# Two prompt pairs between the sample's streams, casts as steps of the plan, and the output projection without a combined weight

### What is the reference?

```python
w_uk = w_ukv[..., :QK_NOPE]
w_uv = w_ukv[..., QK_NOPE:]
q_lat = jnp.einsum('bthn,rhn->bthr', q_nope, w_uk)
o_lat = mla_attend(q_lat, q_rope, ckv_all, krope_all, None)   # mla_prompt(...) for the prompt
o_mla = jnp.einsum('bthr,rhv->bthv', o_lat, w_uv).reshape(B, T, MLA_W)
mix = jnp.einsum('btc,cd->btd', jnp.concatenate([y_lru, o_mla], axis=-1), w_out)
x = x + rms_norm(mix, g_post_mix)
hid = jax.nn.relu(jnp.einsum('btd,df->btf', rms_norm(x, g_pre_mlp), w_up))
ff = jnp.einsum('btf,fd->btd', jnp.square(hid), w_down)
x = x + rms_norm(ff, g_post_mlp)
```

### What does the change do?

- Attention order: sample stream 0, pair 0, stream 1, pair 1, streams 2 and 3, pairs 2 to 15. The sample block is the third to be mixed (SAMPLE_AT = 2): feed-forward tile 0 is now pairs 0 and 1, tile 1 the sample block and pair 2.
- The sample has own buffers for olatT, oln and y_lruT; its queries lie in a stretch of KT and krT that the prompt fills later; keys of a cache quarter go to two places in turn instead of three.
- The 16 casts are steps (x) of the plan with a semaphore each; each pair of weight chunks of tile 0 waits for its own cast.
- W_comb is gone: a mix multiplies the latent output by W_uv (v_mm), VectorE copies it to omlaT, and 8 matmuls with w_out_bf for each half of the width follow. w_out comes through the staging tiles of w_in and is cast by VectorE, instead of in two casting transfers.
- PLAN is a new order throughout. In the first plan, feed-forward begins at attention step 112 and tile 0 ends at attention step 129, front step 138; in the new one these are steps 84, 130 and 138.

```diff
-NMIX = 14
-NCOMB = 17
+NMIX = 16
+NCOMB = 8
+NCAST = 16
+GROUPS = [("s", st) if kind == "s" else ("p", st) for kind, st in (("s", 0), ("p", 0), ("s", 1), ("p", 1), ("s", 2), ("s", 3), ("p", 2))]
+GROUPS += [("p", p) for p in range(3, NOWN)]
+SAMPLE_AT = 2
+MIX_OF = list(range(SAMPLE_AT)) + [SAMPLE] + list(range(SAMPLE_AT, NOWN))
+MIX_AT = {q: m for m, q in enumerate(MIX_OF)}
+def score_place(n):
+
+    return 16 + 8 * (n % 2)
+def attention_steps():
 
     out = [("k", 0, 0)]
-    for st in range(4):
+    for kind, g in GROUPS:
+        if kind == "p":
+            out += [("p", g, i) for i in range(4 * g + 6)]
+            continue
         for i in range(NSU):
-            out.append(("u", st, i))
-            n = 4 * st + i // 4 + 1
+            out.append(("u", g, i))
+            n = 4 * g + i // 4 + 1
             if i % 4 == 1 and n < 16:
                 out.append(("k", n // 4, n % 4))
...
-        "f": iter([(fg_sample, step) for step in SAMPLE_STEPS] + [(fg, (i, p)) for p in range(NOWN) for i in range(4 * p + 6)]),
+        "x": iter([(cast, (i,)) for i in range(NCAST)]),
+        "f": iter([(fg, step) for step in STEPS]),
...
+    t.qlatT_s = t.KT[:, 1024:2048].rearrange("p (h t) -> p h t", h=8)
+    t.qrT_s = t.krT[:, 1024:2048].rearrange("p (h t) -> p h t", h=8)
...
     def comb(i):
-
-        if i < 16:
-            if i == 0:
-                pe.wait_ge(s["d_wout"], 32)
-            if i >= 2:
-                pe.wait_ge(s["s_prodc_dve"], i // 2) if i % 2 == 0 else pe.wait_ge(s["s_prodc_act"], 16 + i // 2)
-            pe.matmul(bank[(F, O0 + 2)[i % 2]][:, :], t.uvT[:, i // 2, :], t.wo_mla[:, i // 2, i % 2 * 512:(i % 2 + 1) * 512],
-                      start=True, stop=True).then_inc(s["s_prod"], 1)
+        pass
...
+    def v_mm(m):
+
+        p = MIX_OF[m]
+        olatT = t.olatT_s if p == SAMPLE else t.olatT
+        if p == SAMPLE:
+            pe.wait_ge(s["s_olats"], 4)
+        else:
+            pe.wait_ge(s["s_olat"], p + 1)
+        take(0, "s_omla", m + 1)
+        take(1, "s_omla", m + 1)
+        for c in range(4):
+            ins = pe.matmul(t.mm[:, c * 256:(c + 1) * 256], t.W_uv[:, c, :], olatT[:, 2 * c:2 * c + 2, :].rearrange("p h t -> p (h t)"),
+                            start=True, stop=True)
+        ins.then_inc(s["s_vmm"], 1)
...
         for dh in range(2):
             mk, _ = take(dh, "s_mixn", m + 1)
             for ct in range(4):
-                pe.matmul(mk[:, :], t.y_lruT[m % 2][:, ct, :], t.w_out_lru[:, ct, dh * 512:(dh + 1) * 512], start=ct == 0, stop=False)
-            for h in range(8):
-                ins = pe.matmul(mk[:, :], t.olatT[:, h, :], t.W_comb[:, h, dh * 512:(dh + 1) * 512], start=False, stop=h == 7)
+                pe.matmul(mk[:, :], y_lruT[:, ct, :], t.w_out_bf[:, ct, dh * 512:(dh + 1) * 512], start=ct == 0, stop=False)
+            for c in range(4):
+                ins = pe.matmul(mk[:, :], t.omlaT[:, c, :], t.w_out_bf[:, 4 + c, dh * 512:(dh + 1) * 512], start=False, stop=c == 3)
             ins.then_inc(s["s_mix"], 1)
...
+    def omlaT_evict(m):
+
+        dve.wait_ge(s["s_vmm"], m + 1)
         dve.wait_ge(s["s_mix"], 2 * m)
-        dve.tensor_copy(t.olatT[:], bank_bf[M[0]][:, :].rearrange("p (h t) -> p h t", h=8)).then_inc(s["s_olat"], 1)
+        v = t.mm[:, :].rearrange("p (c h t) -> p c h t", c=4, h=2)
+        dve.tensor_copy(t.omlaT[0:64], v[0:64, :, 0, :])
+        dve.tensor_copy(t.omlaT[64:128], v[64:128, :, 1, :]).then_inc(s["s_omla"], 1)
...
     def cast(n):
 
-        pool.dma_start(out=t.wff_bf[2 * n:2 * n + 2], in_=t.w_ffn[2 * n:2 * n + 2]).then_inc(s["d_wup" if n < 8 else "d_wdn"], 16)
+        pool.dma_start(out=t.wff_bf[2 * n:2 * n + 2], in_=t.w_ffn[2 * n:2 * n + 2]).then_inc(s[f"d_cast{n}"], 16)
 
     def front(k, q):
-        if q in (1, 2) and k % 5 == 2 and k < 20:
-            cast(4 * q + 4 + k // 5)
+        pass
...
             if n + 3 < 16:
                 cache_load(n + 3)
-            if n % 2:
-                cast(n // 2)
...
+    def w_out_load(i):
+
+        if i < 2:
+            sp.wait_ge(s["s_win"], 7 + i)
+        else:
+            sp.wait_ge(s["s_wout"], i - 1)
+        sp.dma_start(out=t.stg_in[i % 2][:, 0:D], in_=w_out_v[i]).then_inc(s[f"d_stg{i % 2}"], 16)
...
-        if c == 0:
-            sp.wait_ge(s["d_wup"], 16 * 8)
-        if c == NUP:
-            sp.wait_ge(s["d_wdn"], 16 * 8)
+        if c < 32 and c % 2 == 0:
+            sp.wait_ge(s[f"d_cast{c // 2}"], 16)
```

More of the change, by code:

```diff
@@ L62, in quarter_place, with sample_blocks @@
     return 8 + 8 * (n % 3)
-def sample_blocks(st, i):
-    return [quarter_place(4 * st + i // 4) + 2 * (i % 4) + e for e in range(2)] if i < NSU - 1 else [NB]
-def sample_steps():
+def score_place(n):
+    return 16 + 8 * (n % 2)
+def sample_blocks(st, i, place):
+    return [place(4 * st + i // 4) + 2 * (i % 4) + e for e in range(2)] if i < NSU - 1 else [NB]
+def attention_steps():
     out = [("k", 0, 0)]
-    for st in range(4):
+    for kind, g in GROUPS:
+        if kind == "p":
+            out += [("p", g, i) for i in range(4 * g + 6)]
+            continue
@@ L86 @@
+_n = 0
+for _i, (_kind, _g) in enumerate(GROUPS):
+    FIRST[_kind, _g] = _n
+    _n += NSU if _kind == "s" else 4 * _g + 4
+    END[_kind, _g] = _n
+    PAIRS_BEFORE[_kind, _g] = sum(kind == "p" for kind, _ in GROUPS[:_i])
+    SAMPLES_BEFORE[_kind, _g] = sum(kind == "s" for kind, _ in GROUPS[:_i])
+UNITS = _n
 SUSE = {}
 SFREE = []
[L88 to L91, removed]
+for _t, _g, _i in STEPS:
+    if _t == "u" or _t == "p" and _i < 4 * _g + 4:
+        _u = FIRST["s" if _t == "u" else "p", _g] + _i
+        SUSE["u", _u] = len(SFREE)
+        SFREE.append(("s_P", _u + 1))
@@ L92 @@
     elif _t == "k":
-        SUSE["k", _st, _i] = len(SFREE)
-        SFREE.append(("s_ktc", 4 * _st + _i + 1))
-        SFREE.append(("s_krtc", 4 * _st + _i + 1))
+        SUSE["k", _g, _i] = len(SFREE)
+        SFREE.append(("s_ktc", 4 * _g + _i + 1))
+        SFREE.append(("s_krtc", 4 * _g + _i + 1))
     elif _t == "t":
[L97 to L101, removed]
@@ L132, with run_program @@
 )
-def run_program(start, comb, fg, fg_sample, front, lru, mix, ff):
+def run_program(start, comb, cast, fg, front, lru, mix, ff):
     start()
@@ L252, in declare @@
     t.w_in_bf = sb("w_in_bf", [128, 8, NIN], BF16)
-    t.w_out_lru = sb("w_out_lru", [128, 4, D], BF16)
-    t.W_comb = sb("W_comb", [128, 8, D], BF16)
+    t.w_out_bf = sb("w_out_bf", [128, 8, D], BF16)
     t.front_off.append(sb_ptr[0])
@@ L257, in declare @@
     t.W_qr = sb("W_qr", [128, 2, 8, 32], BF16)
+    t.W_uv = sb("W_uv", [128, 4, 128], BF16)
     t.Wa_bd = sb("Wa_bd", [128, 4, 128], BF16)
@@ L316, in declare @@
     t.olatT = sb("olatT", [128, 8, 128], BF16)
+    t.olatT_s = sb("olatT_s", [128, 8, 128], BF16)
+    t.oln_s = sb("oln_s", [128, 2, 128], BF16)
+    t.y_lruT_s = sb("y_lruT_s", [128, 4, 128], BF16)
+    t.krc = sb("krc", [128, 3, 8, 32], BF16)
+    t.omlaT = sb("omlaT", [128, 4, 128], BF16)
     oln_off = sb_ptr[0]
@@ L384 @@
 ]
-SEMS += [f"d_wt{n}" for n in range(NTAIL)]
+SEMS += [f"d_wt{n}" for n in range(NTAIL)] + [f"d_cast{n}" for n in range(NCAST)]
 def build_nc():
@@ L453, in start @@
         jobs = [uq4[:, c, h, 0:64] for c in range(2) for h in range(8)]
-        for h in range(8):
-            jobs += [ukv3[:, h, 0:64], ukv3[:, h, 64:128]]
+        jobs += [ukv3[:, h, 0:64] for h in range(8)]
         for src in jobs:
@@ L567, in out_tr @@
     def out_tr(m):
-        _, mb = take(0, "s_olat", m + 4)
-        pe.wait_ge(s["s_on"], m + 4)
+        p = MIX_OF[m]
+        _, mb = take(0, "s_olat", p + 1)
+        pe.wait_ge(s["s_on"], p + 1)
         for h in range(8):
@@ L638, in mix, with fg_pair @@
     def mix(k, j):
-        if k == 2 and j:
+        if k == 2 and MIX_OF[j] != SAMPLE:
             out_tr(j)
         elif k == 4:
+            v_mm(j)
+        elif k == 6:
             mix_mm(j)
-        elif k == 12:
+        elif k == 14:
             mix_tr(j)
-    def fg(i, p):
+    def fg_pair(i, p):
         nu = 4 * p + 4
@@ L705, in fg_sample @@
             sc, _ = score_bank(SUSE["u", u])
-            for e, kb in enumerate(sample_blocks(st, i)):
+            for e, kb in enumerate(sample_blocks(st, i, score_place)):
                 ks = slice(kb * 128, (kb + 1) * 128)
-                pe.matmul(sc[:, e * 256:(e + 1) * 256], t.KT[:, ks], t.qlatT[0][:, :, toks], start=True, stop=False)
-                ins = pe.matmul(sc[:, e * 256:(e + 1) * 256], t.krT[:, ks], t.qrT[0][:, :, toks], start=False, stop=True)
+                pe.matmul(sc[:, e * 256:(e + 1) * 256], t.KT[:, ks], t.qlatT_s[:, :, toks], start=True, stop=False)
+                ins = pe.matmul(sc[:, e * 256:(e + 1) * 256], t.krT[:, ks], t.qrT_s[:, :, toks], start=False, stop=True)
             ins.then_inc(s["s_S"], 1)
@@ L712, in fg_sample @@
             v = i - 2
-            u = SBASE[st] + v
-            if i == 2 and st > 1:
-                pe.wait_ge(s["s_on"], st - 1)
```

(95 more changed lines are left out.)

184 lines of the change are left out of this document (95 added, 89 removed).

### What does the profiler show before the change?

The page is one execution under the profiler, slowest core; times in us unless marked ns, Lnnn a source line. Parts: engine busy times, 40 slices in busy tenths (PEclk is TensorE's granted clock), DMA queues, the critical chain, the costliest instruction groups (busy, mean ns, idle before and its releaser), DMA issues.

```text
span 1470.1 us, 34982 instructions; the slowest of 8 cores (1442.3 to 1470.1 us)
## 1 busy us (share of the span) xinstructions
PE 1283.2 (87%) x11792; PEld 974.2 (66%) x11792; DVE 602.2 (41%) x1267; ACT 859.0 (58%) x1846; POOL 232.7 (16%) x253
## 2 busy tenths in 40 slices
PE   3557877279989999999999999999999999999977
PEld 1445555167757767786878687868776777757756
DVE  3414245323564463457334534361434434251212
ACT  3436675153666557566656766677576766666512
POOL 2112211032003103100310031003100130003103
PEclk9768998689999999999999999999999999999989
DMA  8999999977736654563565245525443353318796
GB/s 219 147 82 113 106 127 131 155 166 197 217 104 177 202 180 123 172 205 103 150 180 171 102 145 164 172 93 152 154 135 119 101 150 116 121 58 264 188 270 211
DMA packets 99994, 225.69 MB, mean 154 GB/s; under 512 B 40560, under 2 KB 47344, under 8 KB 99824
## 3 DMA queue, kind: packets, MB, share of 16 engines
q1 hardware_dynamic: 73904, 199.16, 46.0%
q0 software_dynamic: 25920, 24.30, 16.1%
HBM read 235.99 MB, written 28.52 MB: 180 GB/s over the span
## 4 chain that ended last, share of the span: by engine, by line
PE 72%; DMA 14%; ACT 5%; issue 4%; DVE 3%; SPq 1%; POOL 0%; ACTq 0%; DVEq 0%; POOLq 0%
PE bank L759 15%; PE bank L778 14%; PE bank L660 7%; PE bank L678 7%; PE bank L661 7%; DMA wr<-wff_bf 7%; DMA V<-cckv 4%; PE bankM L585 4%; PE bankM L516 4%; PE bankM L583 2%; PE bankM L529 2%; DMA stg_in<-w_in 2%; PE bankM L497 1%; PE bankM L551 1%; PE bank L708 1%
## 5 line engine op out<-in xcount | busy, mean ns | idle before, releaser
L1004 ACT ACTIVATE PT<-bank 128x512 bf16<-128x512 f32 x576 | 335.0, 596 | 133.9 <-PE bank L661 98.7
L759 PE MATMUL bank<-xn2T,wr 128*128 128x256 bf16 x2048 | 249.7, 276 | 23.6 <-DMA wr<-wff_bf 14.5
L1491 POOL TENSOR_TENSOR hid<-rl 128x512 bf16<-128x512 f32 (+1 forms) x144 | 150.7, 1048 | 749.4 <-ACT rl L1043 539.0
L778 PE MATMUL bank<-wr,hid 128*128 128x256 bf16 x2072 | 252.4, 274 | 15.5 <-DMA wr<-wff_bf 13.5
L678 PEld LDWEIGHTS bank<-V,PT 128*128 128x128 bf16 x2176 | 166.3, 98 | 123.8 <-issue 7.6
L759 PEld LDWEIGHTS bank<-xn2T,wr 128*128 128x128 bf16 x2048 | 196.8, 99 | 54.9 <-issue 29.6
L778 PEld LDWEIGHTS bank<-wr,hid 128*128 128x128 bf16 x2072 | 197.8, 98 | 42.0 <-issue 18.7
L660 PE MATMUL bank<-qlatT,KT 128*128 128x512 bf16 x544 | 206.8, 380 | 15.0 <-ACT PT L1004 8.9
L678 PE MATMUL bank<-V,PT 128*128 128x129 bf16 x2176 | 210.8, 220 | 3.1 <-ACT PT L1004 2.9
L661 PE MATMUL bank<-qrT,krT 128*128 128x512 bf16 x544 | 206.8, 380 | 0.0
L1043 ACT ACTIVATE rl<-bank 128x512 f32<-128x512 f32 x128 | 76.6, 598 | 132.1 <-PE bank L759 131.7
(11 more groups left out here) (188 smaller groups left out, 1803.2 us busy)
## 6 DMA issues: line engine op xcount, KB each, us to landing
wr<-wff_bf SPq DMA_DIRECT2D x259, 512.0 KB, 4.2
x_in<-xp_all SPq DMA_DIRECT2D x33, 512.0 KB, 4.6
wff_bf<-w_ffn POOLq DMA_DIRECT2D x16, 1024.0 KB, 18.6
wt<-wff_bf SPq DMA_DIRECT2D x29, 512.0 KB, 9.2
x<-xp_all SPq DMA_DIRECT2D x16, 512.0 KB, 5.0
y_own<-ff_sb SPq DMA_DIRECT2D x16, 512.0 KB, 3.1
stg_in<-w_in SPq DMA_DIRECT2D x8, 720.0 KB, 5.5
V<-cckv POOLq DMA_DIRECT2D x16, 256.0 KB, 10.0
```

The source lines that it names most:

```text
L759: ins = pe.matmul(out[:, f2 * n:(f2 + 1) * n], w[:, ch, f2 * 128:(f2 + 1) * 128], t.xn2T[:, ch, 0:n], start=ch == 0, stop=ch == 7)
L778: ins = pe.matmul(out[:, tt * 256:(tt + 1) * 256], t.hid[:, fc, tt * 128:(tt + 1) * 128], w[:, fc % 8, :], start=fc == 0 and tt == 0, stop ...
L1004: act.activation(t.PT[u % 3][:, 0:n], src, AF.Exp, scale=ATTN_SCALE).then_inc(s["s_P"], 1)
L1491: pool.tensor_tensor(t.hid[:, 2 * i:2 * i + 2, 0:n], r, r, ALU.mult).then_inc(s["s_hid"], 1)
```

### What were the times without the change?

| | |
|---|---|
| time, median of 3 runs | 1472.35 us (1465.58 to 1477.08) |
| the profiled execution | 1471.6 us, span of its slowest core 1470.1 us |
| spans of the eight cores | 1442.3 to 1470.1 us, granted clock 0.955 to 0.972 |
| busy: PE / ACT / DVE / POOL | 1283.2 / 859.0 / 602.2 / 232.7 us |
| DMA | 225.69 MB, mean 154 GB/s |

### What was predicted before the run?

TensorE was taken to bound the kernel after about 400 us and to be starved by transfers before; 1472 - 22 (mix) - 20 (start) + 2 (last mix) = 1432 us, range 1398 to 1464.

### What happened to the run time?

Run time went down by 0.9%.

| | before | after |
|---|---|---|
| median (5 runs each) | 1468.87 us (1464.92 to 1477.08) | 1455.08 us (1452.19 to 1455.73) |
| ratio, 95% interval | | 0.991 (0.9883 to 0.9937) |
| end of feed-forward tile 0, mean of 8 cores | 396.4 us | 387.4 us |
| from there to the end, mean of 8 cores | 1064.8 us | 1058.3 us |
| span, mean of 8 cores | 1461.1 us | 1445.7 us |

The change is 0.9% faster, some 14 us, where 40 us were forecast. The start gave 9.0 us and all that follows 6.5 us. In some executions, whatever the kernel, one half of the chip shows a lower granted clock and takes some per cent longer; the ratios leave these out, so a ratio is not just the quotient of two medians.

A forecast was written before the change was run, and what follows sets the result against it.

The forecast's parts named there:

- the shorter mix: Output projection: 5.2 us of TensorE per mix becomes 3.9 us, 1.3 us less in each of 17 mixes, 22 us.
- a fuller start: First 400 us: pairs 0 and 1 and the first feed-forward tile fill cache waits, casts spread out; about 20 us back.
- 2 us lost at the last mix: The new VectorE copy and its wait cannot hide in the last mix, costing some 2 us.
- the new copy on VectorE hides: In all mixes but the last, the copy and its wait hide behind attention and feed-forward steps.
- both plans stand at the same number of steps: At tile 0's end front and attention step counts match, with nearly the same bytes transferred, so only part of idle time returns.
- TensorE starves on cache quarters and feed-forward weights: Before about 400 us TensorE waits 25.0 us for cache quarters and 14.5 us for feed-forward weights, in queues shared with casts.
- The second reading: At the start, DMA engines are at 70 to 90% or more in the first ten slices, so about 20 us returns.
- The strongest way to the other side: Tile 0's weight loads, cache quarters and casts compete; tile ends some 35 us later, 1485 us; chance of slower 0.08.

### Why was the prediction right or wrong?

The forecast was 1432 us, 40 us less: 22 us for the shorter mix (the output projection), 20 us for a fuller start, and 2 us lost at the last mix. Measured were 1455.08 us against 1468.87 us, ratio 0.991 (0.9883 to 0.9937): the time lies in the range, but the gain is a third of the forecast and under 1%.

**The main cause.** The shorter mix did give its 20 us, but the start gave 9 us where 20 were expected, and the new order of steps after feed-forward tile 0 took 13 us back. In means of the eight cores: 9.0 us sooner at the end of tile 0 (396.4 to 387.4 us), 19.9 us for the mix, 13.1 us lost to the order, and 0.3 us more lost, less than this stretch varies from run to run; together 15.5 us, and the mean span fell by 15.4 us. So the forecast missed 13.1 us by the order and 11.0 us by the start.

**The term of the mix: right.** It said 1.3 us of TensorE for each of 17 mixes, 22 us, nearly all of it in the stretch where TensorE is bound, less 2 us at the last mix. With the matmuls of a mix as many as before (16 on the latent output in place of W_uv's four and eight on its result), the kernel took 1475.12 us instead of 1455.08 us, and the stretch after tile 0, which holds 14 of the 17 mixes, was 19.9 us longer. That the new copy on VectorE hides was right too: without W_uv's matmuls and the copy, the stretch after tile 0 was only 3.7 us shorter.

**The step that failed: the sum had no term for the order after tile 0.** The prediction noted that both plans stand at the same number of steps at the end of tile 0 and used it for the start alone; it took TensorE's few waits after that as given. They are not: they belong to the order. The changed kernel with as many matmuls in a mix as before was busy as long on TensorE behind tile 0 (1017.72 against 1017.13 us on core 2), and waited 45.8 instead of 35.5 us: the waits for the softmax rose from 15.2 to 20.3 us in all, those for the gates of the recurrence from 1.4 to 4.6 us. With the old order of steps from tile 0 on, and every buffer and semaphore of the change kept, that stretch was 1065.1 us instead of 1078.2 us; the kernel before has 1064.8 us, and the same stretch repeats within 3 us from run to run. Which places of the new order cost it was not tried one by one.

**The second step that failed: the size of the start's term.** 20 us were expected and 9.0 us came. Two readings stood behind it. The first is that TensorE starves on cache quarters and feed-forward weights, in transfer queues shared with the casts. Together these waits hardly changed: 35.3 us before and 34.4 us after, in means of the eight cores. (Only the cache quarters are in GpSimd's queue with the casts; the weights are loaded by SyncE.) What shrank is a wait that the prediction did not name, the largest of the stretch: TensorE waited 29.0 us for the scaled input xs of the fronts before and 13.5 us after. Some 20 us of it were one wait at about 260 us, behind a load of x that landed after 37 us; it is 1.8 us or less in the changed kernel. That it went because the casts no longer bunch there fits the forecast, but no run shows it by itself.

The second reading is that the transfers bind the start as a whole, so that only a part comes back. Against the gain stood a new wait of TensorE at about 80 us, for VectorE's copy of the keys: 33.8 us in the mean of the eight cores where the kernel before has 5.8 us. Loading w_out by casting transfers again, without VectorE, or moving the first two casts behind it left the end of tile 0 at 389.4 and 388.6 us (387.4 us in the change), while the hole went to another transfer or to a later time. But the transfers were not slow by their bytes. From 70 to 90 us the engines moved 23 GB/s while busy, with 1607 packets of some 12 bytes among them: the store of conv_s, a small result that leaves in 2048 pieces. With the rows first copied together by GpSimd and stored as 128 pieces of 192 bytes it landed after 2.8 to 7.0 us instead of 26.8 to 51.3 us, and the ratio to the kernel before went from 0.991 to 0.9743. The same edit gave the kernel before 0.6% only, and the change 1.7%. (It also lets GpSimd issue its first weight cast 10 us later in the changed kernel, which was not run by itself.) So the 12-byte store held the start of the changed kernel much more than that of the kernel before, although it took about as long there (36.9 to 48.6 us). From 80 to 120 us TensorE of the kernel before was busy 20.1 us and that of the changed kernel 9.9 us, in means of the eight cores; with the compact store they are busy 29.9 and 30.8 us, but the kernel before keeps its wait behind the load of x and is busy 11.8 us from 240 to 280 us instead of 16.5 us. Which part of the new start made it so sensitive is not separated; taking away the hand-over of w_out to VectorE, or the early casts, won nothing while the store was there. With the compact store on both sides the change is worth 2.0% (0.9743 / 0.9941), and tile 0 ends at 352.5 us instead of 379.5 us: 27 us sooner, more than the 20 us forecast for the start.

The Trainium skill says in "DMA: Bandwidth & Descriptors", under "Why a DMA increments its semaphore by 16 and not by 1", that one descriptor moves one contiguous run of the last dimension. The trace agrees: the last dimension of the store was 3 values, its packets held some 12 bytes, and the packets of the whole kernel fell from 100089 to 98170 with the compact store, 1919 fewer, where 2048 pieces became 128.

**The strongest way to the other side** was that late transfers end tile 0 some 35 us later. A stall of that length did come (34.2 us of TensorE at one wait, core 0), but the new order of the start made up for it: tile 0 ended sooner, not later.

### What carries over to other kernels?

When a change comes with a new fixed order of all engines, price the order as a term of its own: even where an engine is 98% busy, its few waits belong to the order, and 13 us of 1060 came from there with no more work done. Read the transfer rate beside the busy share of the DMA engines: busy at 23 GB/s is not bound by bytes, and the packet sizes name the suspect; only a run without it shows that it is the cause. Read the waits of a stretch down from the largest: the one that the prediction left out was the one that the change removed. When one wait is removed and another of the same length appears in its place, look for what makes all transfers of that time late.

### What did the runs show of the hardware?

- A store of 24 KB in pieces of 12 bytes took 26.8 to 51.3 us to land beside casting transfers of 1 MB, and loads of 512 KB issued near it took 33 and 42 us (core 0); in pieces of 192 bytes it took 2.8 to 7.0 us, and the loads 12.5 and 5.7 us (core 2). With the first two casts moved to a later time the 12-byte store still took 14.7 and 20.9 us on the two cores where its landing is recorded.
- On core 2 the granted clock of TensorE was 0.56 from 80 to 120 us, where it was busy 10.08 of 40 us, and 0.92 in the same stretch with the compact store, busy 29.13 us; 1.00 of full speed is the upper of its two levels (2.4 GHz), 0.5 the lower (1.2 GHz).
- Between chips the start differed and the rest did not: the kernel before took 1471.84 us on one chip and 1456.73 us on another, kernels with the same new start ended tile 0 at 388.3 and 377.6 us there, and the stretch after it stayed the same (1058.3 us for the change, 1059.0 us with the compact store).
